# Stores of zeros and of the sample's h2 moved to ScalarE's queue, the shared expert's last store waited for by its readers, buffers cleared in two parts

## The edit

Four things are changed. The fourteen stores of zeros go from SyncE's queue, behind the shared expert's weight loads, to the beginning of ScalarE's stream in the output phase. The sample tile's h2 is stored from ScalarE's queue, its x1 still from SyncE's. The shared expert's last output goes to a buffer of its own, and the end of the routing phase no longer waits for its store; GpSimd (before it touches the accumulator) and SyncE (before it overwrites the weight buffer that holds the new buffer) wait for it in the expert phase. The two gather buffers are cleared by two instructions, the second behind VectorE's first copy.

```diff
--- before.py
+++ after.py
@@ -2361,15 +2361,10 @@
                 if i >= 2:
                     store(i - 2)
             load_shared(sp, a, w_next, shared_land)
-
-            sp.wait_ge(zero_made, 1)
-            for name in ("h2", "acc"):
-                sp.dma_start(scr[name][SEQ + NS:TRASH], zero[0:NS]).then_inc(z_out, 16)
-                sp.dma_start(scr[name][TRASH:ACC], zero[:]).then_inc(z_out, 16)
-            for i in range(ACC // P):
-                sp.dma_start(scr["acc"][ACC + i * P:ACC + (i + 1) * P], zero[:]).then_inc(z_out, 16)
             store(NTL - 2)
-            store(NTL - 1)
+            sp.wait_ge(x1_made, 2 * NTL)
+            for src, dst in halves(TILES, x1, scr["x1"]):
+                sp.dma_start(dst, src).then_inc(x1_out[0], 16)
             sp.wait_ge(z_out, 16 * (4 + ACC // P))
             sp.wait_ge(shared_land, 64)
             for out in (x1_out, h2_out):
@@ -2410,6 +2405,12 @@
                     act.wait_ge(aff_ps, g)
                 nc.scalar.copy(affT[:, 0:n], psum[:, 6, 0:n]).then_inc(affT_made, 1)
 
+            act.wait_ge(zero_made, 1)
+            for name in ("h2", "acc"):
+                act.dma_start(scr[name][SEQ + NS:TRASH], zero[0:NS]).then_inc(z_out, 16)
+                act.dma_start(scr[name][TRASH:ACC], zero[:]).then_inc(z_out, 16)
+            for i in range(ACC // P):
+                act.dma_start(scr["acc"][ACC + i * P:ACC + (i + 1) * P], zero[:]).then_inc(z_out, 16)
             for i in range(NTL):
                 if i >= 1:
                     turned(i - 1)
@@ -2427,6 +2428,9 @@
                 if i == 5:
                     read_affT(0)
             read_affT(1)
+            act.wait_ge(h2_made, NTL)
+            for src, dst in halves(TILES, h2, scr["h2"]):
+                act.dma_start(dst, src).then_inc(h2_out[0], 16)
             turned(TILES)
             read_affT(2)
 
@@ -2620,7 +2624,7 @@
 
 def shared_buffers(room):
 
-    return {"w13": room.take(KD, 2 * FE), "w2": room.take(2, D), "br": room.take(EXPERTS)}
+    return {"w13": room.take(KD, 2 * FE), "w2": room.take(2, D), "br": room.take(EXPERTS), "y_last": room.take(HALF)}
 
 
 def load_shared(sp, a, w, land):
@@ -2753,19 +2757,19 @@
                 nc.scalar.copy(hidT[:, i % 2, :, 0:n], psum[:, 2, 0:2 * n].rearrange("p (k c) -> p k c", k=2)
                                ).then_inc(hT_made, 1)
                 act.wait_ge(dn_ps, i + 1)
-                if i >= 2:
+                if 2 <= i < TILES:
                     act.wait_ge(y_out[i % 2], 16 * (i // 2))
                 if i < TILES:
                     nc.scalar.copy(ysh[:, i % 2], psum[:, 4:6, :].rearrange("p a b -> p (a b)")).then_inc(y_read, 1)
                     act.wait_ge(y_read, i + 1)
                     act.dma_start(scr["acc"][i * P:i * P + n], ysh[:, i % 2]).then_inc(y_out[i % 2], 16)
                 else:
-                    nc.scalar.copy(ysh[:, i % 2, 0:HALF], psum[:, 4, :]).then_inc(y_read, 1)
+                    nc.scalar.copy(w_shared["y_last"], psum[:, 4, :]).then_inc(y_read, 1)
                     act.wait_ge(y_read, i + 1)
                     for c in range(2):
                         act.dma_start(scr["acc"][SEQ:TOK, c * HALF:(c + 1) * HALF],
-                                      ysh[c * NS:(c + 1) * NS, i % 2, 0:HALF]).then_inc(y_out[i % 2], 16)
-            act.wait_ge(y_out[0], 16 * 6)
+                                      w_shared["y_last"][c * NS:(c + 1) * NS]).then_inc(r["last_out"], 16)
+            act.wait_ge(y_out[0], 16 * 4)
             act.wait_ge(y_out[1], 16 * 4)
 
         @block.vector
@@ -3125,6 +3129,8 @@
                 e = load(sp, T_EXP + rank, 0, EXPERTS - 1)
                 sp.wait_ge(w_land[rank % 2], 32 * (rank // 2))
                 sp.wait_ge(w2_land[rank % 2], 16 * (rank // 2))
+                if rank == QUEUES - 1:
+                    sp.wait_ge(r["last_out"], 32)
                 fetch_up(sp, a, wx, e, rank, w_land[rank % 2])
                 fetch_down(sp, a, wx, e, rank, w2_land[rank % 2])
             count = load(sp, T_FETCHES, 0, FETCHES)
@@ -3164,9 +3170,10 @@
             nc.gpsimd.memset(spare[:], 0.0).then_inc(spare_clear, 1)
             pool.wait_ge(spare_clear, 1)
             pool.wait_ge(idx_put, RING)
-            pool.wait_ge(hg_clear, 1)
             for j in range(1, RING):
+                pool.wait_ge(hg_clear, j)
                 gather(j)
+            pool.wait_ge(r["last_out"], 32)
             for c in range(2):
                 if c:
                     pool.wait_ge(added, 16)
@@ -3235,9 +3242,10 @@
                 nc.vector.tensor_tensor(hid[:], sa[:, par], psum[:, 2 + par, FE:2 * FE], ALU.mult
                                         ).then_inc(hid_made, 1)
 
-            nc.vector.memset(hg_rest[:].rearrange("p r d -> p (r d)"), 0.0).then_inc(hg_clear, 1)
+            nc.vector.memset(hg_rest[:, 0], 0.0).then_inc(hg_clear, 1)
             nc.vector.memset(y[:, 0, 512:D], 0.0).then_inc(y_dve, 1)
             read_hT(dve, nc.vector.tensor_copy, 0, 1, 0, hT_dve)
+            nc.vector.memset(hg_rest[:, 1], 0.0).then_inc(hg_clear, 1)
             read_hT(dve, nc.vector.tensor_copy, 0, 2, 1, hT_dve)
             hidden(0, 1)
 
@@ -3526,7 +3534,7 @@
         clear_sems(nc)
         r = {"wx": wx, "tab": sb("tab", [1, T_LEN], I32), "slot_tok": sb("slot_tok", [P, P], I32),
              "slot_add": sb("slot_add", [P, STEPS], I32), "slot_gate": sb("slot_gate", [P, STEPS]),
-             "rows0": sb("rows0", [P, D]), "rows0_land": new_sem(nc, "rows0_land"),
+             "rows0": sb("rows0", [P, D]), "rows0_land": new_sem(nc, "rows0_land"), "last_out": new_sem(nc, "last_out"),
              "wx_land": [new_sem(nc, f"wx_land{i}") for i in range(2)],
              "w2_land": [new_sem(nc, f"w2_land{i}") for i in range(2)]}
         route_phase(nc, cst, psum, a, scr, mixT, aff, r, w_shared)
```

## The computation

```python
    mixed = jnp.concatenate([_rms_norm(y_ssm, ...), _rms_norm(y_att, ...)], axis=-1) @ p['w_out']
    x = _layer_norm(ALPHA * x + g1 * mixed, p['ln1_g'], p['ln1_b'])
    h = x * (1 + sc2) + sh2
    ffn = _moe_ffn(h.reshape(b * t, D_MODEL), ...)          # 64 experts, 6 for each token, and a shared one
    x = _layer_norm(ALPHA * x + g2 * ffn, p['ln2_g'], p['ln2_b'])

def _moe_ffn(h, w_router, b_router, w_e1, w_e3, w_e2, w_s1, w_s3, w_s2):
    aff = jax.nn.sigmoid(h @ w_router)
    _, eidx = lax.top_k(aff + b_router, TOP_K_EXPERTS)      # 6 of 64
    gates = gsel / sum(gsel) * ROUTED_SCALE
    ...
    y = lax.map(expert_block, (slot_tok.reshape(n_blocks, MOE_BLOCK), block_e))    # _swiglu of the slots' rows
    routed = jax.ops.segment_sum(y * slot_gate, slot_tok, ...)
    return routed + _swiglu(h, w_s1, w_s3, w_s2)
```

## The kernel as it stood

| | |
|---|---|
| time, median of 3 runs | 2304.68 us (2303.04 to 2304.96) |
| the profiled execution: time, span | 2302.25 us, 2300.5 us |
| granted TensorE clock, mean | 0.903 of full speed |
| PE busy / DVE / ACT / POOL | 84% / 38% / 26% / 19% of the span |

### Profiler output for the unedited kernel

One profiled execution on the slowest core, in us unless ns is written; L12 is line 12 of the kernel. 1 busy time (PEld: TensorE's weight loads), 2 busy tenths in 40 slices (PEclk: granted clock), 3 DMA queues, 4 the chain that ended last, 5 costly groups with the idle time before them and its releaser, 6 DMA issues. The chain is left out here.

```text
span 2300.5 us, 29570 instructions
## 1 busy us (share of the span) xinstructions
PE 1941.2 (84%) x9053; PEld 998.1 (43%) x9054; DVE 875.8 (38%) x1927; ACT 589.8 (26%) x1192; POOL 442.3 (19%) x799
## 2 busy tenths in 40 slices
PE   4799978963488778878998989999999999999955
PEld 1466666521166555444444543433434334333322
DVE  6210047589778553226556621111111111111107
ACT  2200013137577732232111111111111111111115
POOL 0220000134301110001440012222222222222210
PEclk8799988985598589988998989999999999999987
DMA  9700020001000045550251478879789888998767
GB/s 360 298 0 1 0 60 3 6 30 38 9 1 1 1 169 210 209 175 34 110 217 66 173 307 274 306 224 321 219 319 347 262 274 295 314 330 312 239 202 284
DMA packets 91985, 402.40 MB, mean 175 GB/s; under 512 B 25370, under 2 KB 32282, under 8 KB 62587
## 3 DMA queue, kind: packets, MB, share of 16 engines
q1 hardware_dynamic: 66882, 305.39, 35.1%
q0 software_dynamic: 23392, 91.27, 14.1%
q10 hardware_dynamic: 1632, 4.75, 0.5%
HBM read 355.93 MB, written 63.95 MB: 183 GB/s over the span
## 5 line engine op out<-in xcount | busy, mean ns | idle before, releaser
L3276 PE MATMUL psum<-wx,hT_x 128*64 128x512 f32 x2208 | 495.9, 601 | 41.4 <-DMA wx<-in_w_e 31.3
L3276 PEld LDWEIGHTS psum<-wx,hT_x 128*64 128x64 f32 x2208 | 184.4, 138 | 351.7 <-issue 351.7
L3202 DVE COPY hT_x<-psum 128x512 f32<-128x512 f32 x69 | 47.7, 691 | 552.5 <-PE psum L3263 552.5
L3316 PE MATMUL psum<-wx,hidT_x 128*64 128x512 f32 x1104 | 252.1, 598 | 1.3 <-ACT hidT_x L3219 1.3
L3219 ACT COPY hidT_x<-psum 128x256 f32<-128x256 f32 x69 | 25.7, 372 | 495.9 <-PE psum L3300 495.9
L3316 PEld LDWEIGHTS psum<-wx,hidT_x 128*64 128x64 f32 x1104 | 73.1, 136 | 128.0 <-issue 118.2
L3253 DVE TENSOR_SCALAR y_x<-psum,slot_gate 128x512 f32<-128x512 f32 x69 | 51.8, 751 | 194.8 <-PE psum L3316 180.8
L3191 POOL DMA_INDIRECT scr_acc<-y_x,add_idx x69 | 110.8, 1606 | 38.9 <-issue 38.9
L2494 PE MATMUL psum<-wx 128*128 128x512 f32 x256 | 112.8, 600 | 1.4 <-PEq L2115 1.4
L3226 ACT ACTIVATE y_x<-psum,slot_gate 128x512 f32<-128x512 f32 x69 | 47.4, 687 | 222.4 <-PE psum L3316 206.3
L1781 PE MATMUL psum<-vk,pT 128*128 128x64 f32 x576 | 84.1, 298 | 8.7 <-ACT pT L1657 8.6
(11 more groups left out here) (725 smaller groups left out, 3156.7 us busy)
## 6 DMA issues: line engine op xcount, KB each, us to landing
wx<-in_w_e SPq DMA_DIRECT2D x201, 1024.0 KB, 10.0
wa<-in_w_ada SPq DMA_DIRECT2D x8, 3072.0 KB, 13.2
xt<-in_x_prompt SPq DMA_DIRECT2D x16, 512.0 KB, 4.8
f<-scr_acc SPq DMA_DIRECT2D x16, 512.0 KB, 13.1
scr_acc<-zero SPq DMA_DIRECT2D x11, 512.0 KB, 13.7
wx<-in_w_out SPq DMA_DIRECT2D x2, 2048.0 KB, 12.1
scr_x<-x SPq DMA_DIRECT2D x8, 512.0 KB, 2.7
scr_h<-h SPq DMA_DIRECT2D x8, 512.0 KB, 3.6
```

The lines of the kernel that those rows point to most:

```text
L3202: copy(hT[:, par, 4 * half:4 * half + 4], psum[:, half, :].rearrange("p (k c) -> p k c", k=4)).then_inc(done, 1)
L3276: mm = pe.matmul(psum[at, 2 + par, :].rearrange("p (j f) -> p j f", j=2), hT[:, par, k, at], w13[:, :, k], start=(k == 0), stop=(k == KD - 1))
L3316: mm = pe.matmul(psum[at, 5 + c, :], hidT[:, k, at], w2[:, k, c * 512:(c + 1) * 512], start=(k == 0), stop=(k == 1))
```

## Timing with the edit

Run time stayed within half a per cent, down by 0.32%.

| | before | after |
|---|---|---|
| median | 2304.71 us (2299.87 to 2309.86, 13 runs) | 2298.18 us (2291.07 to 2300.88, 13 runs) |
| ratio | | 0.9968, 95% interval 0.9957 to 0.9979 |
| profiled execution: time, span | 2302.25 us, 2300.5 us | 2300.88 us, 2299.1 us |

The change makes the kernel 0.32% faster: 6.5 us by the medians, 7.4 us by the ratio (4.8 to 9.9). The forecast was 5.7 us, with a time of 2299.0 us.

What follows compares the result with a forecast made beforehand. TensorE was taken to bound the kernel from the output projection to the last expert, standing still at two phase borders. Savings there gave 2304.7 - 3.3 - 2.4 = 2299.0 us, range 2295.5 to 2302.5.

Steps and rivals of the forecast that it cites:

- The main cause: End of the output phase: the zeros keep the DMA engines full just ahead of the sample's stores; TensorE idles 5.84 us.
- Output border: End of the output phase: without the zeros, x1 lands at about 1212 us with the last copy; 3.3 us saved.
- Zeros hidden at the start of ScalarE's stream: Start of the output phase: 14 issues at 0.95 us need 13.2 us, ending near 1077, before ScalarE's first work at 1081.41.
- Routing border: End of routing: without the wait for the shared expert's last store, the expert phase begins earlier; 2.4 us saved.
- The split clear: Expert phase: first copies come some 0.7 us earlier, but the second step waits for weights, so worth nothing beyond earlier weight fetch.
- The warned-of way to slower: Output phase: each zero issue on ScalarE takes 3.32 us, free only near 1110; about 2316 us, chance of slower 0.06.

Runs made afterwards that it cites:

- the output edits alone: The kernel before with only the zeros and the sample tile's h2 moved to ScalarE's queue, routing's end and the clearing as before: 2300.65 us, ratio 0.9976.

## Afterwards

### Why the prediction was right, and where it was not

The time was forecast well: 2299.0 us against 2298.18, 5.7 us saved against 6.5. The main cause was named, but two sizes were off and two effects were left out, the clock and the earlier gather. In the traces they came to +1.1, -1.3, -0.75 and +1.3 us and nearly cancelled, so the closeness of the sum is in part luck.

- **The main cause is the 6.8 MB of zeros.** Stored from SyncE's queue just ahead of the last tiles, they kept the DMA engines at nine tenths or more until about 1215 us, and the last stores of x1 and h2 landed late: the last at 1215.92 us, 1.34 us ahead of routing's first matmul, while the last compute had ended at 1211.68. With the zeros alone put back on SyncE, and all else changed, the kernel takes 2302.71 us (2.0 us under the kernel before by the medians, ratio 0.9998), and from the last score copy to routing's first matmul it takes 6.15 us instead of 1.28 (5.80 us before the change). With h2 alone put back it is 1.83 us and 2298.09 us.
- **Output border, forecast 3.3 us, measured 4.4 us.** The forecast was for the end of the output phase, where the last stores must land before routing starts. It took them to land at about 1212 us and left some two microseconds for the border itself. With the engines free the last x1 stores, issued from 1210.41 for 1.14 us, landed 2.3 us behind their issue (5 to 7 us before), at 1213.35 us, ahead of the last score copy at 1214.15, and the border, from that copy's start, took 1.28 us. The bare length of a border was the part taken too high.
- **The clock was left out, 0.75 us given back.** The forecast moved all later work one for one with its start. TensorE had been idle for 5.84 us at the border before and is idle for 1.32 us after, and the work behind it runs longer at the half clock: 16.36 us to the first matmul on the chosen experts against 15.61. The clock rose 3.64 us behind routing's first matmul before and 5.15 us behind it after; half of the 1.51 us between them is the 0.75 us. In eight traces that stretch is 15.42 and 15.61 us where the border is 6.15 and 5.80 us, 16.03 where it is 1.83, and 16.17 to 16.37 where it is 1.27 or 1.28. The clock had fallen ahead of the border in both kernels, and why it rises later behind a shorter border is not shown.
- **Zeros hidden at the start of ScalarE's stream: right, but with no room.** The forecast had 0.95 us for each issue and 13.2 us in all. They took 17.57 us (1066.51 to 1084.08 us), 1.28 us each for the last ten; the loads of x were being issued beside them. VectorE's result that ScalarE waits for was there at 1083.98 us, and ScalarE began at 1084.12 us, 0.14 us behind it, where it had been 0.03 us before. So it was already 0.1 us late, and a few more stores would have delayed the first tile.
- **Routing border, forecast 2.4 us, measured 1.1 us.** The forecast was that the expert phase begins so much sooner when the end of routing doesn't wait for the shared expert's last store. It did say that the gather of the first rows may then be waited for, but gave it no price. The gather is issued at 1336.72 us, lands at 1340.96 us, and the phase starts 0.34 us later. With that gather moved into the next phase, the interval from the store's issue to the phase's first copy fell from 3.49 to 1.82 us (4.59 before the change), but the transposes, which need its rows, came 8.1 us later and the kernel took 2302.37 us. The store's wait alone, put back, cost 0.68 us.
- **The split clear, forecast worth nothing, took 1.3 us off the start of the second step.** The forecast read the wait ahead of the second step's matmuls as a wait for weights that nothing but an earlier fetch could shorten. It is a wait for the first gather: TensorE's stream reads five register values behind that gather's landing, and the matmuls follow the landing by 4.75 us before and 4.74 us after. With the buffers cleared in two parts the gather is issued 2.02 us behind the phase's first transposes instead of 3.09 us, and lands after 10.71 us instead of 12.04. With one clear that step begins 16.79 to 17.12 us behind the phase's first transposes, with two 15.42 to 15.57 us, while the first weight loads are issued 0.73 or 0.74 us behind the first transposes in both. With the clears alone put back together, the time was 2298.38 us (ratio 0.9979 against 0.9968), so no effect on the whole time is resolved.

In the two traces: 4.44 us less in the output phase, 0.32 us less in routing and its border (1.1 saved, 0.75 given back by the clock), 1.34 us less to the second step: 6.1 us, beside 6.5 us by the medians. Up to the start of the final phase only 5.1 us of it are left in these two executions, so that the second step's 1.3 us last to the end is not shown.

The warned-of way to slower, zero issues of 3.32 us each on ScalarE, did not come; 3.32 us was the time of h2's two issues behind the backlog, and the same pair takes 1.10 us without it.

### What to carry to other kernels

Where a phase ends with small stores that must land, look at the DMA share of the 20 us ahead of them: bulk stores that nobody waits for soon belong where the engines are idle, and moving them pays more than moving the small stores to another queue. Before a compute engine's queue is given such stores, add up their issues at the price under load, as they stand in the way of that engine's own work. A wait that is taken away shows only up to the next one: look for what else lands at the same border, an indirect gather among it, and price that. Before a wait is put down to the transfer that the view names, compare its end with the landings: in the kernel before the change the weights had landed 8.4 us ahead of the matmul that the view put down to them.

### What the runs showed of the hardware

- An issue's time depends on the backlog: two 128 KB stores took 1.10 to 1.24 us on a free queue, 1.88 to 3.32 us behind 6.8 MB of stores; ten of 512 KB took 9.46 us on SyncE and 12.78 us on ScalarE.
- The end of a phase waited for a gather of GpSimd that no instruction there waits for: 3.49 us with it, 1.82 us without it. In four kernels the next phase began 0.33 to 0.34 us behind the gather's landing.
- Where the landing of a store ended the output phase, the next phase's first matmul came 1.31 to 1.34 us behind it, in three kernels.
- TensorE's five register reads and the loop's start ahead of the second step took 4.65 to 4.72 us up to its first matmul, in all eight traces.
- The same gather of 128 rows took 4.2 us to land with few transfers beside it and 9.0 us next to six weight loads and a second gather.
- A shorter gap ahead of a phase did not give it the full clock sooner. In both kernels the clock is at half at the phase's start (windows of 0.54 and 0.50), and the stretch behind it is 0.4 to 1.0 us longer where the gap was shorter. The Trainium skill ("TensorE: Matmul & The Clock Gate", section "What's actually happening") has the clock set at one of two levels by how busy TensorE has been; that there are two levels agrees with the windows here (0.50 and 1.00, others are mixtures).
- The second step's 32 matmuls took 8.78 us in three of the eight profiled executions (before, after and the output edits alone) and 7.09 us in the five others, with the same instructions. It is the clock. Windows over them, of after and then of the kernel with the wait put back, in the columns of the windows above:

```profile
1356.80:1360.80 4.00, 4.00 (x12) 1.55 (x14) 0.00 (x0) 0.00 (x0) 2.01 (x4) 0.57 1.02 420
```

```profile
1355.90:1362.90 7.00, 6.99 (x32) 2.63 (x32) 0.00 (x0) 0.00 (x0) 2.21 (x5) 1.00 1.01 417
```

Such differences, 1.7 us here, come and go between kernels with the same instructions there and are one reason why stretches and not spans are compared.
